# Even and odd k in two accumulators

### What is the reference?

```python
# first block
p = h @ w_in[l].astype(h.dtype)
... # four mixers on the columns of p
y = jnp.concatenate([y_a, y_b, y_c, y_d], axis=-1) @ w_out[l].astype(h.dtype)
x = x + rms_norm(y, post_mix_norm[l])
h = rms_norm(x, pre_ffn_norm[l])
y = conv_ffn(h, ffn_up[l], ffn_conv_w[l], ffn_conv_b[l], ffn_down[l])
x = x + rms_norm(y, post_ffn_norm[l])

# second block
x = x + 0.5 * swiglu(rms_norm_2(x, ffn1_norm), ffn1_w_gate, ffn1_w_up, ffn1_w_down)
h = rms_norm_2(x, mix_norm)
proj = h @ w_in
... # two kinds of attention give o_dil and o_diff
y = jax.nn.sigmoid(g_dil) * (o_dil @ w_dil_branch) + jax.nn.sigmoid(g_diff) * (o_diff @ w_diff_branch)
x = x + y @ w_out
x = x + 0.5 * swiglu(rms_norm_2(x, ffn2_norm), ffn2_w_gate, ffn2_w_up, ffn2_w_down)

def swiglu(h, w_gate, w_up, w_down):
    return (jax.nn.silu(h @ w_gate) * (h @ w_up)) @ w_down
```

### What was edited?

In eight of the products each tile has a second accumulator of the same form in two further banks, which the mixers and attention use in other stages. Products with even k go to the first and products with odd k to the second. When the tile is taken, VectorE adds both halves of the second accumulator to the copied cross part, one after the other with a wait between, and only then the main part. The tiles that are computed joined are as before.

```diff
@@ class Product
+    def place_apart(self, core, last_joined=False):
+
+        self.apart, self.sum0 = core.second, core.sums
+        core.sums += self.bodies * len(self.tiles) - last_joined
@@ class Core, accumulators
+        self.second = self.wide[0][:, :, :].rearrange("p (j h b) c -> p j h (b c)", j=2, b=2)
@@ multiply_pair
+    into = [acc[:, t % 2, :, :], prod.apart[:, t % 2, :, :]]
+    low_into = [acc[:, t % 2, 0, :], prod.apart[:, t % 2, 0, :]]
     for k in ks:
         if before is not None:
             before(t, prod.first[t] + k0 + k)
-        core.nc.tensor.matmul(acc[:, t % 2, :, :], core.high[:, u % SLOTS, k, :],
-                              parts[:, prod.first[t] + k0 + k, :, :], start=(k0 + k == 0), stop=False)
+        core.nc.tensor.matmul(into[k % 2], core.high[:, u % SLOTS, k, :],
+                              parts[:, prod.first[t] + k0 + k, :, :], start=(k0 + k < 2), stop=False)
     for k in ks:
-        core.last = core.nc.tensor.matmul(acc[:, t % 2, 0, :], core.low[:, u % SLOTS, k, :],
+        core.last = core.nc.tensor.matmul(low_into[k % 2], core.low[:, u % SLOTS, k, :],
                                           parts[:, prod.first[t] + k0 + k, 0, :],
-                                          start=False, stop=(k0 + k == prod.tiles[t] - 1))
+                                          start=False, stop=(k0 + k >= prod.tiles[t] - 2))
@@ take_tile
     dve.wait_ge(core.cross_ready, i * len(prod.tiles) + (prod.tile0 + t + 1))
+    if prod.apart is not None:
+        cross = core.cross[:, t % 2, :]
+        for half in range(2):
+            core.nc.vector.tensor_tensor(cross, prod.apart[:, t % 2, half, :], cross, ALU.add).then_inc(core.apart_added, 1)
+            dve.wait_ge(core.apart_added, i * 2 * len(prod.tiles) + (2 * prod.sum0 + 2 * t + half + 1))
     core.nc.vector.tensor_tensor(out, acc[:, t % 2, 0, :], core.cross[:, t % 2, :], ALU.add).then_inc(core.acc_free, 1)
@@ whole
+        for p, last_joined in ((p_out, True), (p_up, False), (p_down, True), (p_up1, False), (p_down1, False),
+                               (p_out2, False), (p_up2, False), (p_down2, True)):
+            p.place_apart(core, last_joined)
```

More of the change, by code:

```diff
@@ L81, in __init__ @@
         self.halves = 0
+        self.apart = None
         self.per_body = len(self.chunks)
@@ L174, in __init__ @@
         self.cross_ready = self.sem("cross_ready")
+        self.apart_added = self.sem("apart_added")
+        self.sums = 0
         self.z_free = self.sem("z_free")
@@ L389, in multiply_pair @@
     ks = range(pair, min(pair + 2, nk))
+    if prod.apart is None:
+        for k in ks:
+            if before is not None:
+                before(t, prod.first[t] + k0 + k)
+            core.nc.tensor.matmul(acc[:, t % 2, :, :], core.high[:, u % SLOTS, k, :],
+                                  parts[:, prod.first[t] + k0 + k, :, :], start=(k0 + k == 0), stop=False)
+        for k in ks:
+            core.last = core.nc.tensor.matmul(acc[:, t % 2, 0, :], core.low[:, u % SLOTS, k, :],
+                                              parts[:, prod.first[t] + k0 + k, 0, :],
+                                              start=False, stop=(k0 + k == prod.tiles[t] - 1))
+        return
+    into = [acc[:, t % 2, :, :], prod.apart[:, t % 2, :, :]]
+    low_into = [acc[:, t % 2, 0, :], prod.apart[:, t % 2, 0, :]]
     for k in ks:
```

### Where does the old version spend its time?

One profiled execution on the slowest core, in us unless ns is written; L12 is line 12 of the kernel. 1 busy time (PEld: TensorE's weight loads), 2 busy tenths in 40 slices (PEclk: granted clock), 3 DMA queues, 4 the chain that ended last, 5 costly groups with the idle time before them and its releaser, 6 DMA issues.

```text
span 3407.3 us, 59138 instructions
## 1 busy us (share of the span) xinstructions
PE 3380.9 (99%) x19590; PEld 2953.4 (87%) x19590; DVE 2250.2 (66%) x2934; ACT 1746.8 (51%) x2591; POOL 541.1 (16%) x508
## 2 busy tenths in 40 slices
PE   9999999999999999999999999999999999999999
PEld 7898888888888888888888888888888888888888
DVE  7868687777754475555555599856687656556544
ACT  5445565555544455445444455544566544444433
POOL 1204111111100011111100056611100111111000
PEclk9999999999999999999999999999999999999999
DMA  6524545555566645555566655554556555555665
GB/s 210 161 94 147 189 152 185 190 190 186 188 187 190 189 157 187 185 191 189 186 184 191 215 173 177 181 167 157 171 192 196 188 188 186 187 192 186 185 192 171
DMA packets 175601, 616.16 MB, mean 181 GB/s; under 512 B 20864, under 2 KB 21408, under 8 KB 175136
## 3 DMA queue, kind: packets, MB, share of 16 engines
q1 hardware_dynamic: 175088, 609.84, 55.7%
q10 hardware_dynamic: 432, 5.24, 0.4%
HBM read 610.81 MB, written 4.19 MB: 180 GB/s over the span
## 4 chain that ended last, share of the span: by engine, by line
PE 95%; DVE 2%; issue 1%; ACT 1%; DMA 0%; POOL 0%; DVEq 0%; SPq 0%; POOLq 0%; ACTq 0%
PE acc L393 60%; PE acc L396 30%; DVE weights_low L279 1%; PE acc L408 1%; PE ps_scale L603 1%; PE ps_narrow L2297 0%; PE ps_wide L2273 0%; ACT weights_high L272 0%; PE acc L411 0%; DVE halves_memory L494 0%; PE ps_wide L1380 0%; PE ps_wide L1426 0%; PE ps_wide L1390 0%; PE ps_wide L1384 0%; DMA weights_raw<-in_w_diff_branch 0%
## 5 line engine op out<-in xcount | busy, mean ns | idle before, releaser
L393 PE MATMUL acc<-moving_halves,weights_high 128*128 128x512 f32 x6400 | 2039.6, 399 | 1.8 <-DVE x_T L2566 1.8
L279 DVE TENSOR_TENSOR weights_low<-weights_raw,weights_high 128x1024 fp32r<-128x1024 f32 (+2 forms) x1184 | 1450.0, 1237 | 738.0 <-ACT weights_high L272 736.7
L272 ACT ACTIVATE weights_high<-weights_raw 128x1024 fp32r<-128x1024 f32 (+2 forms) x1184 | 1220.6, 1032 | 797.5 <-PE acc L396 771.6
L396 PEld LDWEIGHTS acc<-moving_halves,weights_low 128*128 128x128 f32 x6400 | 1204.1, 188 | 284.2
L396 PE MATMUL acc<-moving_halves,weights_low 128*128 128x256 f32 x6400 | 1259.3, 278 | 0.0
L393 PEld LDWEIGHTS acc<-moving_halves,weights_high 128*128 128x128 f32 x6400 | 980.3, 189 | 13.3 <-issue 9.8
L393 PE MATMUL acc<-gated_halves,weights_high 128*128 128x512 f32 x2024 | 635.6, 395 | 0.0
L488 ACT ACTIVATE cross_products<-acc 128x256 f32<-128x256 f32 x509 | 194.6, 382 | 693.8 <-PE acc L396 693.7
L396 PEld LDWEIGHTS acc<-gated_halves,weights_low 128*128 128x128 f32 x2024 | 380.2, 188 | 89.9
L511 POOL TENSOR_TENSOR stage_scratch<-unscaled,token_scale 128x256 f32<-128x256 f32 x264 | 217.9, 826 | 1302.6 <-DVE unscaled L494 778.2
L396 PE MATMUL acc<-gated_halves,weights_low 128*128 128x256 f32 x2024 | 397.6, 278 | 0.0
(11 more groups left out here) (361 smaller groups left out, 1972.3 us busy)
## 6 DMA issues: line engine op xcount, KB each, us to landing
weights_raw<-in_w_in SPq DMA_DIRECT2D x271, 512.0 KB, 4.0
weights_raw<-in_ffn_up SPq DMA_DIRECT2D x176, 512.0 KB, 4.3
weights_raw<-in_ffn_w_gate SPq DMA_DIRECT2D x176, 512.0 KB, 4.1
weights_raw<-in_ffn_w_up SPq DMA_DIRECT2D x176, 512.0 KB, 4.6
weights_raw<-in_ffn_w_down SPq DMA_DIRECT2D x160, 512.0 KB, 3.9
weights_raw<-in_ffn_down SPq DMA_DIRECT2D x80, 512.0 KB, 4.2
weights_raw<-in_w_out SPq DMA_DIRECT2D x64, 512.0 KB, 3.8
weights_raw<-in_ffn_w_down SPq DMA_DIRECT2D x32, 256.0 KB, 2.7
```

Of the source, the lines that this page charges most:

```text
L272: core.nc.scalar.activation(core.high[:, slot, k0:nk, :].rearrange("p a b -> p (a b)"), core.raw[:, slot, k0 * P:nk * P], ACT.Copy).then_i ...
L279: core.nc.vector.tensor_tensor(core.low[:, slot, k0:nk, :].rearrange("p a b -> p (a b)"), core.raw[:, slot, k0 * P:nk * P], core.high[:, s ...
L393: core.nc.tensor.matmul(acc[:, t % 2, :, :], core.high[:, u % SLOTS, k, :], parts[:, prod.first[t] + k0 + k, :, :], start=(k0 + k == 0), s ...
L396: core.last = core.nc.tensor.matmul(acc[:, t % 2, 0, :], core.low[:, u % SLOTS, k, :], parts[:, prod.first[t] + k0 + k, 0, :], start=False ...
```

### What were the times without the change?

| | |
|---|---|
| median of 3 runs | 3406.97 us (3406.35 to 3409.04) |
| profiled execution, its own time | 3409.16 us |
| its span | 3407.3 us |
| TensorE matmul busy | 3380.9 us (99%), 19,590 instructions |
| VectorE busy | 2250.2 us (66%), 2,934 instructions |
| ScalarE busy | 1746.8 us (51%) |
| GpSimd busy | 541.1 us (16%) |
| DMA | 616.16 MB, mean 181 GB/s |
| share of the chain that ended last | TensorE 95%, VectorE 2%, ScalarE 1% |

### What happened to the run time?

Change in run time: +0.15%.

The changed kernel takes 3412.26 us (median of 20 runs, 3410.86 to 3413.60); the kernel before takes 3406.91 us (20 runs, 3405.36 to 3409.38) beside it. The ratio is 1.0015, with a 95% interval of 1.0009 to 1.0021: a small, real loss of 5.35 us. The profiled execution of the changed kernel took 3412.36 us, with a span of 3410.5 us.

A forecast was written before the change was run, and what follows sets the result against it. The prediction took TensorE to set the time. It summed 3407 + 3 for the interwoven first bodies + 2 for VectorE's convolved-stage load to 3412 us, but predicted 3411 us, range 3403 to 3430.

The forecast's parts named there:

- Alternating the accumulators saves nothing: Matmuls of the changed products: adding to the same bank back to back costs nothing visible, so no gain from alternating.
- one change of bank: Convolved feed-forward product, 1303.05 to 1303.28 us: the tile and bank change, yet the step is 0.23 us as elsewhere.
- sixteen mixer matmuls of 112 ns: Mixer products, 1.79 us in all, said to write separate places; 12 attention products mostly adding also take 112 ns each.
- a wait for the accumulator: Rival for 14 ns beside each matmul: up to 189 us gained, about 3218 us; faster by over 0.2% given 0.12.
- The longer emptying is hidden in an ordinary body: All 341 tiles: 0.9 us more emptying, nearly all hidden because the accumulator is wanted only a tile, 5.6 us, later.
- About 1 us at each of three interwoven first bodies, 3 us in all: Where a first body interweaves its two tiles, the longer emptying shows: perhaps 1 us at three places.
- Two microseconds for VectorE's load in the convolved stage: Convolved stage: VectorE rises from 392.06 to about 474 of 510.00 us, its waits nearly used up; 2 us added.

### Why was the prediction right, and where a term was not?

The main cause of the measured loss of 5.35 us: VectorE needs 0.9 us longer to empty a tile, and at three places, where a first body interweaves two tiles, TensorE wants the accumulator back before that is done. In the trace the changed kernel falls behind by 0.92, 0.87 and 0.88 us there, and by 0.69 us in the body behind one of them. With one accumulator kept in these six tiles alone the kernel took 3408.13 us where the change takes 3412.26. With the additions alone and no second accumulator it took 3411.57 us, and with the alternation alone, without the additions, 3407.16 us, beside 3407.12 for the kernel before.

*Alternating the accumulators saves nothing: right.* The prediction read this from one change of bank that the kernel before makes at every tile's end, where the next matmul starts 0.23 us later as at every other place. That reading holds. It also took sixteen mixer matmuls of 112 ns for ones that each write a place of their own, beside twelve of attention that add. The program has eight products there, each recorded as two matmuls (64 records for four rounds of eight), so these rows do not set adding against not adding, and the conclusion does not rest on them. In the changed kernel, and in the one with the alternation alone, a pair of k still takes 0.69 to 0.70 us, 1,536 columns at 2.4 GHz (the granted clock is 1.00 of full speed in these windows) taking 0.64 of it. The rest, some 14 ns for each matmul, is therefore not a wait for the accumulator. What it is stays open: each matmul loads its weights anew, and no run here took that away. The Trainium skill ("TensorE: Matmul & The Clock Gate", section "Wait — 56ns, not 53.3ns?") tells of a fixed cost of about 2.5 ns for each matmul beside its columns. The trace has several times that for these fp32r matmuls; the measurement decides.

*The longer emptying is hidden in an ordinary body: right.* The accumulator is wanted again a tile later, 5.6 us. Between 474 and 1197 us of the trace, and between 1217 and 1943 us, the changed kernel loses at most 0.1 us against the one before. One ordinary body is an exception: at the end of the second body of the convolved stage, where VectorE had 0.89 us to spare before the change, TensorE waits 0.34 us.

*About 1 us at each of three interwoven first bodies, 3 us in all: right in place and size.* The steps between the traces are 0.92, 0.87 and 0.88 us. What the term left out is what stands behind the additions in VectorE's order: 0.69 us more in the second body of the convolved stage. That such a second blow exists is shown with four more additions in the first bodies alone: 3415.17 us, with three waits of 1.5 us for the accumulator and two of 0.7 us for the low parts of the weights in the bodies that follow.

*Two microseconds for VectorE's load in the convolved stage: wrong.* The load came as forecast, 464.75 us busy of 510.00 (the forecast said 474), but it cost nothing in the stage's steady part. It only ate VectorE's waits, which shrank from 0.5 to 0.9 us around each emptied tile to 0.2 us or none. With the same load (463.89 us) and the six tiles put back, 0.27 us is lost in the stage's second body and nothing behind it in that stage, and the kernel took 3408.13 against 3407.12 us.

So the sum, 3412 us (the forecast put it at 3411 without a reason), came near the measured 3412.26 in part by luck. The first bodies and the one behind them cost 3.4 us where it had 3. The load in the convolved stage by itself cost some 0.3 us where it had 2. The rest came from places that it had put at nothing. By the medians the six tiles put back give more than that, 4.1 us, but the two traces show only 2.6 us of it at these bodies. Another 0.85 us lies between down and gate/up, where that kernel's mean granted clock over 30 us was 0.94 in its profiled execution and the changed kernel's 0.89.

One of those places is the start of the second block's w_in. The last tile of the product before has to be emptied before the last of the new activations can be made. The chain that ended last in the changed kernel (start us, us, what) runs through it there:

```profile
1943.13 0.34 DVE cross_products L520
...
1943.50 0.44 DVE cross_products L520
...
1943.96 0.44 DVE stage_scratch L522
...
1944.42 0.43 DVE x_T L977
```

In the kernel before the chain stays on TensorE at this place. The step is 0.35 us, it is there with the additions alone (0.35) and with the six tiles put back (0.34), and it is absent with the alternation alone. The prediction had no term for a product's last tile. Two steps of 0.4 us in that w_in, beside attention, are there in the changed kernel and with the additions alone. They are absent with the alternation alone and also with the six tiles put back, though that kernel has the same additions there; why is not shown. What is left of the 5.35 us, under 1 us, is below what these runs tell apart.

### What carries over to other kernels?

Before paying for a second accumulator, find a place in the trace where the matmuls already change banks; if the step there is the same as elsewhere, alternating buys nothing. Price a longer emptying not by its mean slack but at the bodies where the accumulator comes back soonest: read from the trace how long before its next use it is empty (0.28 us here), take that from what the emptying grows by (0.91 us), and count also what stands behind it in its engine's order. VectorE, busy 91% beside a full TensorE, cost nothing here in the steady part of a stage in which it works several chunks ahead. And before the difference of two traces is read as the effect of a change, compare the granted clock place by place: one stretch at half clock moved the distance by 1.55 us here, beside a loss of 5.35.

### What did the runs show of the hardware?

The granted clock fell in one execution and stayed in another at the same place of the program. With TensorE busy 2.24 of 4 us (2184 to 2188) in the kernel before, the clock was 0.57 over the next 4 us; with 1.89 of 4 us busy (2188 to 2192) in the changed kernel it stayed at 1.00. The matmuls of that stretch took 1.55 us longer at 1.2 GHz than at 2.4.

GpSimd's multiplication by the token scale, which the change doesn't touch, became slower in gate/up. Between 1240 and 1740 us the kernel before has

```profile
L511 POOL TENSOR_TENSOR stage_scratch<-unscaled,token_scale 128x256 f32<-128x256 f32 x82 | 65.9, 803 | 391.2 <-DVE gated_halves L1138 210.2 <-DVE unscaled L494 181.0
```

and the changed one

```profile
L539 POOL TENSOR_TENSOR stage_scratch<-unscaled,token_scale 128x256 f32<-128x256 f32 x83 | 101.8, 1226 | 360.2 <-DVE gated_halves L1166 215.3 <-DVE unscaled L522 144.9
```

One takes 1226 ns instead of 803 in the mean. The mean hides two kinds: about half of them (41) take 0.86 us in both kernels, and the others went from 0.75 to 1.59 us. With the additions alone it is 1228 ns, with the alternation alone 804, so it comes from VectorE's new order and not from PSUM. The timelines show which overlap it is for the second kind (VectorE and GpSimd, first before, then changed):

```profile
1405.13 0.75 POOL L511 TENSOR_TENSOR stage_scratch<-unscaled,token_scale 128x256 f32<-128x256 f32 x1 [5.13 <-DVE gated_halves L1138]
1405.46 1.50 DVE L279 TENSOR_TENSOR weights_low<-weights_raw,weights_high 128x1024 fp32r<-128x1024 f32 x1 [0.49 <-ACT weights_high L272]
```

```profile
1253.52 1.22 DVE L289 TENSOR_TENSOR weights_low<-weights_raw,weights_high 128x1024 fp32r<-128x1024 f32 x1
1253.76 1.59 POOL L539 TENSOR_TENSOR stage_scratch<-unscaled,token_scale 128x256 f32<-128x256 f32 x1 [5.04 <-DVE gated_halves L1166]
1254.94 1.49 DVE L289 TENSOR_TENSOR weights_low<-weights_raw,weights_high 128x1024 fp32r<-128x1024 f32 x1 [0.20 <-ACT weights_high L282]
```

Before, VectorE sat idle when the multiplication began; the low part started 0.33 us into it and was the one that became longer, 1.50 us instead of 1.22. In the changed kernel VectorE is later, so the high part of the weights is ready and the low part starts at once. The multiplication now begins inside a low part: that one keeps its 1.22 us, and the multiplication takes 1.59. So it is the order of the starts that decides which of the two is held up. All cases from 1240 to 1740 us agree: 41 low parts that started into a multiplication took 1.49 us in the mean before, and in the changed kernel 42 low parts into which one started took 1.22 us each. The Trainium skill ("GPSIMD Engine Reference", section "8. Key points") says that GpSimd shares its interfaces to SBUF with VectorE, with contention for VectorE instructions that have two inputs in SBUF; the low part is one of those, and these rows agree. Here it costs next to no time: TensorE falls behind by no more than 0.1 us from 1217 to 1943 us.
